# Reordered splits, later row loads, a nine-slot ring and a shorter inverse root in a hybrid SSM and convolution layer on eight cores

**Profile.** How to read it: one execution, slowest core, us unless ns; L and a number is a source line. 1 busy time by engine, 2 the same in 40 slices (tenths; PEclk the granted TensorE clock), 3 DMA queues, 4 the chain that set the end, 5 groups by cost and what they waited for, 6 DMA issues and landing times.

```text
span 220.4 us, 3799 instructions; the slowest of 8 cores (219.0 to 220.4 us)
## 1 busy us (share of the span) xinstructions
PE 209.2 (95%) x1428; PEld 175.8 (80%) x1428; DVE 186.1 (84%) x464; ACT 90.4 (41%) x153; POOL 1.8 (1%) x8
## 2 busy tenths in 40 slices
PE   8999998999999999999999999999999999979970
PEld 8988886888999997444549998999998888766860
DVE  0668999999995999999999999617579999989955
ACT  2557487800838413001010100224369764867440
POOL 1000000100000000000000000000000000000000
PEclk9999999999999999999999999999999999996997
DMA  5999999999999489899989999999999999960002
GB/s 131 327 294 313 323 331 339 340 326 335 328 300 274 157 221 260 274 259 311 295 241 260 266 278 280 258 280 399 303 326 344 333 333 331 320 242 12 3 0 95
DMA packets 16866, 58.63 MB, mean 266 GB/s; under 512 B 1872, under 2 KB 2256, under 8 KB 16848
## 3 DMA queue, kind: packets, MB, share of 16 engines
q1 hardware_dynamic: 16704, 58.13, 84.4%
q10 hardware_dynamic: 144, 0.26, 0.4%
HBM read 57.86 MB, written 0.52 MB: 265 GB/s over the span
## 4 chain that ended last, share of the span: by engine, by line
PE 46%; DVE 38%; DMA 7%; issue 3%; ACT 2%; SPq 2%; DVEq 0%; ACTq 0%
PE banks L1305 18%; PE banks L1277 8%; PE banks L1278 8%; PE banks L1279 8%; DMA raw<-in_w_units 7%; DVE rot L1041 5%; DVE rot L705 5%; DVE tree L705 4%; DVE ring_lo L705 2%; SPq L433 2%; PE banks L1376 2%; PE banks L1392 1%; DVE s_i L1061 1%; DVE rot L1029 1%; DVE tree L961 1%
## 5 line engine op out<-in xcount | busy, mean ns | idle before, releaser
L1305 PEld LDWEIGHTS banks<-hx,raw 128*128 128x128 f32 x576 | 65.0, 191 | 1.1 <-issue 0.9
L1305 PE MATMUL banks<-hx,raw 128*128 128x128 f32 (+1 forms) x576 | 65.7, 275 | 0.0
L705 DVE TENSOR_TENSOR ring_lo<-raw,ring_hi 128x1024 fp32r<-128x1024 f32 (+1 forms) x41 | 45.1, 1129 | 7.1 <-ACT ring_hi L486 6.6
L486 ACT ACTIVATE ring_hi<-raw 128x1024 fp32r<-128x1024 f32 (+1 forms) x41 | 38.4, 976 | 7.8 <-DMA raw<-in_x_slabs 3.8
L1317 PE MATMUL banks<-raw,hx 128*128 128x512 f32 x64 | 28.3, 597 | 0.0
L1317 PEld LDWEIGHTS banks<-raw,hx 128*128 128x128 f32 x64 | 11.9, 190 | 14.3 <-issue 14.1
L542 ACT ACTIVATE gelu_part<-gelu_part 128x128 f32<-128x128 f32 x4 | 1.2, 309 | 35.0 <-DVE gelu_part L1097 35.0
L1277 PE MATMUL banks<-wu_hi,ring_hi 128*128 128x512 f32 x32 | 12.6, 393 | 0.8 <-DVE ring_lo L705 0.8
L1278 PE MATMUL banks<-wu_lo,ring_hi 128*128 128x512 f32 x32 | 12.5, 390 | 0.0
L1279 PE MATMUL banks<-wu_hi,ring_lo 128*128 128x512 f32 x32 | 12.5, 389 | 0.0
L1041 DVE TENSOR_TENSOR_SCAN rot<-small,rot 128x128 f32<-128x128 f32 x32 | 12.4, 458 | 0.0
(11 more groups left out here) (189 smaller groups left out, 362.4 us busy)
## 6 DMA issues: line engine op xcount, KB each, us to landing
raw<-in_w_units SPq DMA_DIRECT2D x87, 512.0 KB, 9.6
rows_x<-in_x_rows SPq DMA_DIRECT2D x8, 512.0 KB, 18.4
raw<-in_x_blocks SPq DMA_DIRECT2D x4, 512.0 KB, 19.9
raw<-in_x_slabs SPq DMA_DIRECT2D x3, 512.0 KB, 12.5
hx<-in_x_ext SPq DMA_DIRECT2D x1, 520.0 KB, 21.7
b_c<-in_b_blk SPq DMA_DIRECT2D x1, 512.0 KB, 8.2
post_row<-in_post_norm SPq DMA_DIRECT2D x1, 512.0 KB, 7.8
ple_row<-in_ple_norm SPq DMA_DIRECT2D x1, 512.0 KB, 8.8
```

The costliest lines, as they stand in the source:

```text
L486: S.activation(hi[:, cols], raw_piece(piece), ACT.Copy).then_inc(hi_done, 1)
L705: return V.tensor_tensor(o, a, b, op)
L1305: last = M.matmul(o[:, cols], w[:, at_k:at_k + P], moving(k), start=(k == 0), stop=(k == k_count - 1))
```

**Timings so far.**

| | us |
|---|---|
| time before, median of 3 (range) | 221.57 (221.41 to 221.71) |
| profiled execution, its own time | 222.19 |
| span of its slowest core (all cores 219.0 to 220.4) | 220.4 |
| TensorE matmul busy | 209.2 (95%) |
| VectorE busy | 186.1 (84%) |
| ScalarE busy | 90.4 (41%) |
| DMA read and written | 57.86 and 0.52 MB |

**Reference program.**

```python
h = rms_norm(x, pre_norm)
u_ssm, g_ssm, xc, bc, cc, g_conv, r_ssm, r_conv = split(h @ w_in)
y = s5_ssm(u_ssm, ...)                          # diagonal state space model
y = gelu(y)
y = y * sigmoid(y @ w_glu + b_glu) * silu(g_ssm)
y_a = y @ w_ssm_out                             # units "so"
z = bc * causal_dwconv(cc * xc, conv_w) * silu(g_conv)
y_b = z @ w_conv_out                            # units "co"
o = (sigmoid(r_ssm) * y_a + sigmoid(r_conv) * y_b) @ w_o          # units "wo"
x = x + rms_norm(o, post_norm)
e = (p @ w_ple) * sigmoid(x @ w_ple_gate)       # units "ple", "gate"
x = x + rms_norm(e, ple_norm)
```

**Modification.** The ring of the tail has nine slots in place of seven, with other addresses for some tiles. The three row loads (post_norm, ple_norm and the core's own x) are issued ahead of ("ple", 0, 0), ("gate", 0, 2) and ("ple", 1, 0) in place of ("glu", 0), ("co", 0, 2) and ("co", 1, 0). The splits of co, so and gate stand earlier in the programs of ScalarE and VectorE. The root of the two last norms has two factors with other constants and one dependent step fewer, and TensorE runs four dummy matmuls in place of three while it waits for x1.

```diff
--- before.py
+++ after.py
@@ -84,11 +84,11 @@
     ACT = mybir.ActivationFunctionType
     AX = mybir.AxisListType
 
-    RAW, RING, TAIL_RING = 14, 4, 7
+    RAW, RING, TAIL_RING = 14, 4, 9
     NORM_PARTS = [(0, 2), (2, NPRIOR + 1)]
     SQ_RING = 6
-    RMS_SCALE = 0.375
-    WARM_UP, IN_WAIT = 22, 3
+    RMS_SCALE = 0.273285
+    WARM_UP, IN_WAIT = 22, 4
 
     weight_index = {u: w for w, u in enumerate(WEIGHT_UNITS)}
 
@@ -136,9 +136,10 @@
             return nc.alloc_sbuf_tensor_at(name, shape, dt, offset=BASE + int(kb * KB))
 
         raw = [at(f"raw{i}", 4 * i, [P, 1024]) for i in range(RAW)]
-        RING_KB = [56, 64, 72, 80, 164, 88, 96]
-        ring_hi = [at(f"ring_hi{i}", RING_KB[i], [P, 1024], f32r) for i in range(TAIL_RING)]
-        ring_lo = [at(f"ring_lo{i}", RING_KB[i] + 4, [P, 1024], f32r) for i in range(TAIL_RING)]
+        HI_KB = [56, 64, 72, 80, 164, 88, 96, 160, 108]
+        LO_KB = [60, 68, 76, 84, 168, 92, 100, 104, 112]
+        ring_hi = [at(f"ring_hi{i}", HI_KB[i], [P, 1024], f32r) for i in range(TAIL_RING)]
+        ring_lo = [at(f"ring_lo{i}", LO_KB[i], [P, 1024], f32r) for i in range(TAIL_RING)]
 
         wu_hi = at("wu_hi", 88, [P, KD, SSM_W], f32r)
         wu_lo = at("wu_lo", 104, [P, KD, SSM_W], f32r)
@@ -147,8 +148,7 @@
         rot = [at(f"rot{i}", 88 + 2 * i, [P, 4, NT]) for i in range(6)]
         s_r = [at(f"s_r{i}", 100 + 4 * i, [P, 4, NT]) for i in range(2)]
         s_i = [at(f"s_i{i}", 102 + 4 * i, [P, 4, NT]) for i in range(2)]
-        og = at("og", 104, [P, D])
-        sig_e = at("sig_e", 108, [P, D])
+        og = at("og", 180.5, [P, D])
         sg = at("sg", 114, [P, KD, NT])
         sgs = at("sgs", 118, [P, KS, NT])
 
@@ -191,7 +191,7 @@
         pw_r = at("pw_r", 160, [P, PAIRS, NT])
         pw_i = at("pw_i", 168, [P, PAIRS, NT])
         b_c = at("b_c", 160, [P, 2, KS, P])
-        xt_hi = at("xt_hi", 180.5, [P, KD, NT], f32r)
+        xt_hi = at("xt_hi", 196.5, [P, KD, NT], f32r)
         xt_lo = at("xt_lo", 172, [P, KD, NT], f32r)
         dbl_a = at("dbl_a", 176, [P, PAIRS * NT // 2])
         dbl_b = at("dbl_b", 180, [P, PAIRS * NT // 2])
@@ -208,6 +208,7 @@
         glu_gate = at("glu_gate", 188.5, [P, KS, NT])
         y2 = at("y2", 186.5, [P, KS, NT])
         e_val = at("e_val", 176, [P, D])
+        sig_e = e_val
         e_gain = at("e_gain", 184.5, [P, D])
 
         hx = at("hx", 192, [P, KD, TX])
@@ -405,13 +406,13 @@
 
                     wait_side(sp, ("e_t", G // 4 - 1))
                     sp.dma_start(b_c[:], b_blk).then_inc(b_loaded, 16)
-                if u == ("glu", 0):
+                if u == ("ple", 0, 0):
 
                     sp.wait_ge(state_ready, KS)
                     sp.dma_start(post_row[:], post_norm.partition_broadcast(P)).then_inc(rows_loaded, 16)
-                if u == ("co", 0, 2):
+                if u == ("gate", 0, 2):
                     sp.dma_start(ple_row[:], ple_norm.partition_broadcast(P)).then_inc(rows_loaded, 16)
-                if u == ("co", 1, 0):
+                if u == ("ple", 1, 0):
                     sp.dma_start(x_own[:], x_nat).then_inc(rows_loaded, 16)
                 if u == ("co", 0, 0):
 
@@ -616,23 +617,23 @@
             conv_hi(1)
             hi_tail("co", 0, 0)
             xc_copy(2)
-            hi_tail("co", 0, 1)
+            hi_tail("co", 0, 2)
             last_tap(2)
-            hi_tail("co", 0, 2)
+            hi_tail("co", 0, 3)
             conv_hi(2)
             xc_copy(3)
-            hi_tail("co", 0, 3)
+            hi_tail("so", 0, 0)
             last_tap(3)
-            hi_tail("so", 0, 0)
+            hi_tail("so", 0, 1)
             conv_hi(3)
-            hi_tail("so", 0, 1)
+            hi_tail("co", 1, 0)
             act.wait_ge(columns_loaded, 16)
             wait_main(act, ("glu", 0))
             for c in range(KS):
                 last = S.activation(glu_gate[:, c, :], ps(("glu", 0))[:, c * P:(c + 1) * P], ACT.Sigmoid,
                                     bias=bglu_col[:, c:c + 1])
             last.then_inc(glu_sig, 1)
-            hi_tail("co", 1, 0)
+            hi_tail("co", 1, 1)
             act.wait_ge(y2_done, 1)
             S.activation(flat(y2_hi[:]), flat(y2[:]), ACT.Copy).then_inc(y2_hi_done, 1)
             act.wait_ge(pt_loaded, 16)
@@ -641,7 +642,7 @@
             merged_hi(0)
             hi_tail("wo", 1, 1)
             merged_hi(1)
-            hi_tail("ple", 1, 0)
+            hi_tail("gate", 0, 1)
 
             def square_o(half):
                 wait_main(act, ("wo", half))
@@ -649,9 +650,8 @@
                              accum_out=ssq_o[:, half:half + 1]).then_inc(osq_done, 1)
 
             square_o(0)
-            hi_tail("gate", 0, 0)
             square_o(1)
-            hi_tail("gate", 0, 2)
+            hi_tail("gate", 0, 3)
             for part in range(len(X_PARTS)):
                 transposed_hi(part)
             hi_tail("gate", 1, 3)
@@ -757,13 +757,12 @@
 
                 a, b, c = va[:, 0:1], vb[:, 0:1], vb[:, 1:2]
                 yield ts(a, ss, more, ALU.add, 1.0 / D, ALU.mult)
-                ts(o.bitcast(i32), a.bitcast(i32), -0.5, ALU.mult, 1597463007.0, ALU.add)
-                yield ts(c, a, -0.5 * RMS_SCALE * RMS_SCALE, ALU.mult)
-                yield stt(b, o, a, o, ALU.mult, ALU.mult)
-                yield stt(b, b, -10.0 / 3.0, b, ALU.add, ALU.mult)
-                yield stt(o, b, 5.0, o, ALU.add, ALU.mult)
-                yield stt(b, o, c, o, ALU.mult, ALU.mult)
-                yield stt(o, b, 1.5, o, ALU.add, ALU.mult)
+                yield ts(o.bitcast(i32), a.bitcast(i32), -0.5, ALU.mult, 1597463007.0, ALU.add)
+                yield stt(a, o, a, o, ALU.mult, ALU.mult)
+                stt(b, a, -4.244913303814371, a, ALU.add, ALU.mult)
+                yield stt(c, a, -0.9041567578535628, a, ALU.add, ALU.mult)
+                yield stt(o, b, 5.27246465847167, o, ALU.add, ALU.mult)
+                yield stt(o, c, 1.7088872095281746, o, ALU.add, ALU.mult)
 
             names = {"mag": MAG_COLUMN}
             loaded = {"are": 0, "aim": 1, "ls": 2}
@@ -1149,16 +1148,17 @@
             conv_product(2)
             lo_tail("co", 0, 2)
             conv_taps(2)
+            lo_tail("co", 0, 3)
             conv_lo(2)
+            lo_tail("so", 0, 0)
             conv_product(3)
-            lo_tail("co", 0, 3)
+            lo_tail("so", 0, 1)
             conv_taps(3)
-            lo_tail("so", 0, 0)
+            lo_tail("co", 1, 0)
             conv_lo(3)
-            lo_tail("so", 0, 1)
             dve.wait_ge(glu_sig, 1)
             V.tensor_tensor(y2[:], glu_gate[:], sgs[:], ALU.mult).then_inc(y2_done, 1)
-            lo_tail("co", 1, 0)
+            lo_tail("co", 1, 1)
             dve.wait_ge(y2_hi_done, 1)
             V.tensor_tensor(y2_lo[:], y2[:], y2_hi[:].bitcast(f32), ALU.subtract).then_inc(y2_ready, 1)
 
@@ -1203,7 +1203,7 @@
             merge_ssm(1)
             lo_tail("wo", 1, 1)
             merged_lo(1)
-            lo_tail("gate", 0, 0)
+            lo_tail("gate", 0, 1)
             dve.wait_ge(rows_loaded, 48)
 
             def normed_product(half):
@@ -1235,10 +1235,8 @@
             for part in range(len(X_PARTS)):
                 residual(part)
             dve.wait_ge(x1_ready, len(X_PARTS))
-            transposed_lo(0)
-            transposed_lo(1)
-            lo_tail("gate", 0, 1)
-            transposed_lo(2)
+            for part in range(len(X_PARTS)):
+                transposed_lo(part)
             lo_tail("gate", 1, 3)
             for part, cols in enumerate(PARTS):
                 first = cols.start % HALF
```

**Outcome.** New time over old: 1.0085, so slower.

| | before | after |
|---|---|---|
| time, median (us) | 221.57 | 223.68 |
| ratio to before, 95% interval | 1 | 1.0085 (1.0071 to 1.0100) |
| profiled execution, its own time (us) | 222.19 | 223.55 |
| span of the slowest core (us) | 220.4 | 221.8 |

The change makes the kernel slower by 0.85% by the ratio, which is 1.9 us; the two medians lie 2.1 us apart. Ratios and ranges leave out single executions in which one die ran slower at a lower clock, as one of the five after, at 248.25 us; medians take in all.

What follows compares the result with a forecast made beforehand. The prediction took TensorE to bound the kernel where the change acts, without recorded idle from 140 to 187 us. Its sum was 221.57 + 1.7 (wait for y_lo) - 0.45 (tail) = 222.8 us, range 221.0 to 223.5.

Steps and rivals of the forecast that it cites:

- The wait of TensorE for y_lo: Conv stretch: VectorE's split waits for a late high half, y_lo ends near 171.8, TensorE waits about 1.7 us.
- The tail: Norms and gate splits behind the conv stretch: gives some time back, net -0.45 us.
- a shorter root: Both last norms: one dependent step fewer, 0.25 us, on each.
- the split moved out of the gate product: Gate splits: the split moved forward no longer stands among them, where TensorE waits late; no size of its own.
- one split more ahead of the norm of o: Ahead of the norm of o: a split of about 1.15 us, half hidden by 0.54 us idle, 0.6 us later.
- The later row loads cost nothing: Row loads issued later: no cost, as they land well before 194 us.
- The fourth warm-keeping matmul falls into an idle wait: TensorE's added dummy matmul: falls into an idle wait; no size given.

**Why the prediction was right in direction and a little too low.**

The main cause of the slower time is the new order of the splits in the conv stretch: VectorE waits 1.77 us there for a high half that ScalarE makes later, and TensorE's later work moves by 1.73 us. The forecast was slower, 222.8 us with a range of 221.0 to 223.5. The median is 223.68 us, 0.2 above the range; by the ratio of 1.0085 to before it is 223.45, just inside.

**The wait of TensorE for y_lo: right in the mechanism.** The prediction said that VectorE's split of the unit (so, 0, 1) would wait for a high half that ScalarE makes only behind the last tap, that the taps would start 1.9 us later and TensorE would wait about 1.7 us. The trace shows the idle 1.77 us on VectorE, the taps 1.86 us later behind the fourth conv product (3.34 in place of 1.48), and 1.73 us on TensorE by the start of its product with merged. That 1.7 came so close is in part luck: the times that the prediction gave, y_lo at 171.8 and the product with y at 170.31, make 1.5, and that product starts 1.58 us later. The prediction also did not name the earlier wait of TensorE, for cv_lo. With the old order of these splits the kernel took 222.32 us in place of 223.68. With a single line moved, that high half ahead of the last tap, it took 222.34. The new order alone, on the kernel before, took 223.88 in place of 221.67.

The Trainium skill, page "Perfetto Trace Analysis", section "Optimization Strategy", advises to look for the gaps on the engine that bounds the stretch and for what releases each. The trace agrees: from 140 to 187 us the two gaps of 0.45 and 0.69 us on TensorE were the only ones, and both name VectorE. They sum to less than the 1.73 us by which later work moved, partly because a recorded matmul of this stretch lasts 0.39 us while the next starts after 0.23. By starts, the two gaps are 0.83 and 1.08 us on core 0.

**The tail: right at the full clock, but nothing of it is left at the low clock.** Expected was a net gain of 0.45 us from a shorter root, the split moved out of the gate product and one split more ahead of the norm of o. In the kernel with the old order put back, cores at the full clock needed 54.11 us from the fourth conv product to the last residual, where it was 54.55: 0.44 us. On core 0 of the changed kernel the terms are +0.51 up to the norm of o, which has one split more ahead of it, -0.24 for each root and -0.46 between the two norms. But cores that fell to the low clock in the gate product needed 54.92 with the old order put back and 54.95 before. In the profiled executions before and after, the slowest core was one of these.

**"The later row loads cost nothing": wrong, as shown with the old order.** The step looked at whether the rows land in time in the old traffic and left out what 1.5 MB near the end of the queue does to the last units. From issue to landing the loads of post_norm, x and ple_norm now take 15.0, 17.4 and 20.3 us on core 5 in place of 7.8, 9.8 and 8.8, and ScalarE waits for gate units on four cores. With the old order the kernel took 222.32 us with late row loads and 221.40 with the loads in their old places. In the changed kernel itself the cores with late units needed no longer than the others in the profiled execution, and no run put the loads back with the new order, so their share of its loss is not shown.

**"The fourth warm-keeping matmul falls into an idle wait": it does, but what the wait does to the clock was left out.** Behind a wait of 1.52 us the granted clock of core 5 was 0.54 from 201 to 203 us. It fell on four cores where it had been two, in one execution of each kernel. A core that falls needed about 0.8 us more than one that does not, where before it was 0.4. With eight dummy matmuls in place of four the changed kernel took 223.09 us in place of 223.68, with overlapping intervals, and all cores of the profiled run kept the full clock; with the old order they brought the time from 222.32 to 221.30. The Trainium skill, page "Perfetto Trace Analysis", section "Matmul Optimizations", says that the matmul engine scales its power with its use, so that matmuls should follow each other closely. The trace agrees on the cores that fell, with 0.54 behind the wait and 1.00 where dummies filled it to 0.64 us; four other cores kept 1.00 behind the same wait.

The sum then: at the full clock, +1.74 from the order and -0.44 from the tail make 1.3 us, close to the forecast of 1.25. At the low clock the same stretch grew by 1.65 us (54.95 to 56.60). The measured 1.9 (2.1 by the medians) is above both; how late loads, low clock and the starts of the cores share the rest was not measured. With the old order, the removal of either the late loads or the low clock brought 0.9 to 1.0 us. No run removed both, so whether the two costs add up is open. Nor did a run take the ring of nine slots back alone; with the old order and the old row loads, the kernel that keeps it is level with before (221.40 against 221.65 us).

**What to carry to other kernels.**

When work is moved forward on two engines that hand tiles to each other, write both programs side by side: a step that one engine now does ahead of a point may need a step that the other still does behind it, and here one line on ScalarE was worth 1.3 us. Loads that are needed late are not free at the end of the queue: with the old order of the splits, putting the three row loads back was worth 0.9 us. The time is that of the slowest of eight cores, so a cost that strikes only some cores can count in full, and a gain that only the other cores have (the tail's 0.44 us) may not count at all.

**What the runs showed of the hardware that I had not expected.**

The clock fell on some cores and not on others with the same program and almost the same wait of TensorE ahead of the transposes. In one profiled execution of each kernel, a wait of 1.48 us before the change left six of eight cores at the full clock. Waits of 1.51 to 1.56 us left four in the changed kernel, and waits of 1.51 to 1.77 us left six in the same kernel with one line on ScalarE moved. With eight dummy matmuls, 0.62 to 0.66 us were left idle: with the new order it fell on no core, and with the old order on one, whose TensorE also stood 0.55 us at the start of the gate product. A row load of 512 KB took 7.8 and 8.4 us from issue to landing on core 5 in its old place, and 15.2 to 21.9 us near the end of the queue, with the old order of the splits in both.
